# Output projection by three products of rounded high and low words, in place of f32 products

## What was changed

The weight of the projection is split once into a high word (rounded, ScalarE) and a low word (the rest, VectorE), and each tile of `y` likewise, two tiles ahead of its use; `project` makes three products (high by high, high by low, low by high) in place of each f32 product. The high words of the weight lie where the slots of `ring` lie, so the first four slots of expert 0 are loaded after the projection. `y_high(i + 2)` follows the copies of `route(i)` in ScalarE's order, and `y_low(i + 2)` stands between `ffn_norm(i)` and `take_logits(i - 1)` in VectorE's. Some semaphores are merged.

```diff
@@ -81,6 +81,8 @@
             return ctx.enter_context(nc.semaphore(name))
 
 
+        with ExitStack() as ahead:
+            wo_hi = ahead.enter_context(nc.sbuf_tensor("wo_hi", [P, KD, D], F32R))
         ring = sb("ring", [P, RAW * SLOT])
         km = sb("km", [P, 2, MEM])
         vm = sb("vm", [P, 2, MEM])
...
@@ -116,6 +118,10 @@
 
         def sb_early(name, shape, dt=F32):
             return early.enter_context(nc.sbuf_tensor(name, shape, dt))
+        with ExitStack() as ahead:
+            y_words = ahead.enter_context(nc.sbuf_tensor("y_words", [P, 2, 2, KD, P], F32R))
+            ahead.enter_context(nc.sbuf_tensor("below_wo_lo", [P, 2048], F32))
+            wo_lo = ahead.enter_context(nc.sbuf_tensor("wo_lo", [P, KD, D], F32R))
         work = sb_early("work", [P, 14336])
         uT = sb_early("uT", [P, NCT, S])
         xh = sb_early("xh", [P, NT, D])
...
@@ -416,14 +424,14 @@
             sp.wait_ge(lru_ss, 1)
             sp.wait_ge(yt_out, ytc[-1])
             sp.wait_ge(o_ss, len(items))
-            for s in range(4):
-                load_slot(0, s)
             sp.wait_ge(op_done, 6 * NT)
             for k in range(3):
                 sp.dma_start(b2_sb[k * E:(k + 1) * E, :], b2[0]).then_inc(b2_in, 16)
-            sp.wait_ge(b1_zero, 1)
+            sp.wait_ge(zeroed, 1)
             for half in range(2):
                 sp.dma_start(b1_raw[half * E:(half + 1) * E, :], b1[0]).then_inc(b1_in, 16)
+            for s in range(4):
+                load_slot(0, s)
             sp.wait_ge(ttab_ready, 1)
             for s in range(4, RAW):
                 load_slot(0, s)
...
@@ -723,8 +731,27 @@
                     exps(j + 2)
             take_o(len(items) - 1)
 
-            act_e.wait_ge(grp_ms, 1)
-            act_e.activation(grp[:, 0:24], grp[:, 0:24], ACT.Sqrt).then_inc(grp_root, 1)
+            def y_high(i):
+                if i == 0:
+                    act_e.wait_ge(lru_gained, LT)
+                    act_e.wait_ge(lru_ss, 1)
+                    act_e.wait_ge(yt_out, ytc[-1])
+                elif i >= 2:
+                    act_e.wait_ge(op_done, 6 * (i - 1))
+                for kk, c, n in y_parts:
+                    m = act_e.activation(y_words[:, i % 2, 0, kk:kk + n, :], uT[:, c:c + n, i * P:(i + 1) * P], ACT.Copy)
+                m.then_inc(y_hi, 1)
+
+            act_e.wait_ge(wout_in, 32)
+            act_e.wait_ge(yt_done, len(items))
+            act_e.activation(wo_hi[:, 0, :], w_out_sb[:, 0, :], ACT.Copy).then_inc(wo_h, 1)
+            y_high(0)
+            for kk in range(1, KD):
+                act_e.activation(wo_hi[:, kk, :], w_out_sb[:, kk, :], ACT.Copy).then_inc(wo_h, 1)
+                if kk == 2:
+                    act_e.wait_ge(grp_ms, 1)
+                    act_e.activation(grp[:, 0:24], grp[:, 0:24], ACT.Sqrt).then_inc(grp_root, 1)
+            y_high(1)
 
             for i in range(NT):
                 act_e.wait_ge(op_out, 6 * i + 6)
...
@@ -739,6 +766,8 @@
                         act_e.wait_ge(lg_done, i - 1)
                     act_e.activation(xrT[i % 2][:, 4 * m:4 * m + 4, :],
                                      ps[:, 6, :].rearrange("p (a b) -> p a b", a=4), ACT.Copy).then_inc(xt_out, 1)
+                if i + 2 < NT:
+                    y_high(i + 2)
 
             def take_xhi(n, g, bank):
...
@@ -1090,16 +1119,25 @@
             pe.wait_ge(yt_out, ytc[-1])
             pe.wait_ge(rt_in, 16 * NRT)
 
+            def three(acc, hi, lo, whi, wlo, first, last, shared=False):
+
+                pe.matmul(acc, hi, whi, start=first, stop=False, skip_group_check=shared)
+                pe.matmul(acc, hi, wlo, start=False, stop=False, skip_group_check=shared)
+                return pe.matmul(acc, lo, whi, start=False, stop=last, skip_group_check=shared)
+
             def project(i):
                 kk = 0
                 for g, tiles in enumerate(groups):
                     for half in range(2):
                         if i:
                             pe.wait_ge(op_out, 6 * (i - 1) + 2 * g + half + 1)
-                        for n, c in enumerate(tiles):
-                            m = pe.matmul(ps[:, 2 * g + half, :], uT[:, c, i * P:(i + 1) * P],
-                                          w_out_sb[:, kk + n, half * HALF:(half + 1) * HALF],
-                                          start=n == 0, stop=n == len(tiles) - 1)
+                        pe.wait_ge(y_lo, i + 1)
+                        for n in range(len(tiles)):
+                            if i == 0 and half == 0:
+                                pe.wait_ge(wo_l, kk + n + 1)
+                            hi, lo = (y_words[:, i % 2, w, kk + n, :] for w in range(2))
+                            whi, wlo = (w[:, kk + n, half * HALF:(half + 1) * HALF] for w in (wo_hi, wo_lo))
+                            m = three(ps[:, 2 * g + half, :], hi, lo, whi, wlo, n == 0, n == len(tiles) - 1)
                         m.then_inc(op_done, 1)
                     kk += len(tiles)
...
@@ -1189,12 +1227,6 @@
                     m = pe.transpose(ps[:, bank + k // 4, k % 4 * P:(k % 4 + 1) * P], xg[:, g, k * P:(k + 1) * P],
                                      ident[:, :])
                 m.then_inc(xgt_done[g], 1)
-
-            def three(acc, hi, lo, whi, wlo, first, last, shared=False):
-
-                pe.matmul(acc, hi, whi, start=first, stop=False, skip_group_check=shared)
-                pe.matmul(acc, hi, wlo, start=False, stop=False, skip_group_check=shared)
-                return pe.matmul(acc, lo, whi, start=False, stop=last, skip_group_check=shared)
 
             pe.wait_ge(xg_in, 32)
             transpose_x(0, 6)
...
@@ -1581,6 +1613,18 @@
             sso = st[:, 96:112].rearrange("p (b two) -> p two b", two=2)
             link(dve.tensor_scalar(grp[:, 8:16], sso[:, 0, :], 1.0 / DL, EPS, ALU.mult, ALU.add))
             dve.tensor_scalar(grp[:, 16:24], sso[:, 1, :], 1.0 / (NM * DH), EPS, ALU.mult, ALU.add).then_inc(grp_ms, 1)
+            def y_low(i):
+                dve.wait_ge(y_hi, i + 1)
+                for kk, c, n in y_parts:
+                    m = dve.tensor_tensor(y_words[:, i % 2, 1, kk:kk + n, :], uT[:, c:c + n, i * P:(i + 1) * P],
+                                          y_words[:, i % 2, 0, kk:kk + n, :].bitcast(F32), ALU.subtract)
+                m.then_inc(y_lo, 1)
+
+            y_low(0)
+            for kk in range(KD):
+                dve.wait_ge(wo_h, kk + 1)
+                dve.tensor_tensor(wo_lo[:, kk, :], w_out_sb[:, kk, :], wo_hi[:, kk, :].bitcast(F32), ALU.subtract).then_inc(wo_l, 1)
+            y_low(1)
             dve.wait_ge(grp_root, 1)
             link(dve.reciprocal(grp[:, 0:24], grp[:, 0:24]))
...
@@ -1636,6 +1680,8 @@
                 if i < NT:
                     residual(i)
                     ffn_norm(i)
+                    if i + 2 < NT:
+                        y_low(i + 2)
                 if i >= 1:
                     take_logits(i - 1)
                     choose(i - 1)
```

More of the change, by code:

```diff
@@ L258, in hymba_layer @@
         w_used, y_half = sem("w_used"), sem("y_half")
-        b1_in, b1_zero, b1_plus, b1_hi, b1_lo, sel_ready, b1_turned = map(
-            sem, "b1_in b1_zero b1_plus b1_hi b1_lo sel_ready b1_turned".split())
+        b1_in, b1_plus, b1_hi, b1_lo, sel_ready, b1_turned = map(
+            sem, "b1_in b1_plus b1_hi b1_lo sel_ready b1_turned".split())
         onehot_ready, ids_done, idx_ready, idxcur_ready, gate_copied = map(
@@ L269, in hymba_layer @@
              "ahi_ready alo_ready combined xgt_done xhi_ready xlo_ready").split())
-        vec_ps, vec_ready, lam_in, lam_exp, gw_in, rroot_ready, spread, lru_gained, kz_zero = map(
-            sem, "vec_ps vec_ready lam_in lam_exp gw_in rroot_ready spread lru_gained kz_zero".split())
+        vec_ps, vec_ready, lam_exp, gw_in, rroot_ready, spread, lru_gained, kz_zero = map(
+            sem, "vec_ps vec_ready lam_exp gw_in rroot_ready spread lru_gained kz_zero".split())
         zeroed, moe_step = sem("zeroed"), sem("moe_step")
+        y_hi, y_lo, wo_h, wo_l = map(sem, "y_hi y_lo wo_h wo_l".split())
+        y_parts = ((0, LRU, LT), (3, Q, LT), (6, QM, 2))
         b2_hi, b2_lo, g_hi, g_lo = map(sem, "b2_hi b2_lo g_hi g_lo".split())
@@ L513, in _ @@
             po.wait_ge(op_done, 6 * NT)
-            po.memset(b1_raw, 0.0).then_inc(b1_zero, 1)
+            po.memset(b1_raw, 0.0).then_inc(zeroed, 1)
             for i in range(2):
@@ L533, in gather_x @@
             def gather_x():
-                po.wait_ge(zeroed, 2)
+                po.wait_ge(zeroed, 3)
                 for g in range(2):
@@ L551, in _ @@
             po.memset(no_index[:, :], 0).then_inc(zeroed, 1)
-            po.wait_ge(zeroed, 5)
+            po.wait_ge(zeroed, 6)
             total = po.value_load(ttab[0:1, TALL:TALL + 1], min_val=1, max_val=NPASS)
@@ L602, in _ @@
             root_of_mean(0)
-            act_e.wait_ge(lam_in, 1)
+            act_e.wait_ge(vec_ready, 1)
```

(6 more changed lines are left out.)

## What the kernel has to compute

```python
y = jnp.concatenate([rms_norm(y_lru, g_out_lru[l]),
                     rms_norm(y_swa, g_out_swa[l]),
                     rms_norm(y_mem, g_out_mem[l])], axis=-1)
h = h + y @ w_out[l]                       # 1024x1024 @ 1024x1024
h = h + moe(rms_norm(h, g_ffn[l]), w_router[l], b_router[l], w1[l], b1[l], w2[l], b2[l])
```

## The kernel as it stood

| what | value |
|---|---|
| time, median of three runs | 2243.44 us (2241.97 to 2243.7) |
| the profiled execution | 2241.86 us, span 2240.1 us |
| PE, DVE, ACT busy over the span | 96%, 64%, 51% |
| share of L1100 (`project`) on the chain that ended last | 5% |
| `project`, one tile on the chain | 15.51 us (four tiles) or 13.81 us (two tiles); the first two stand together |
| L1598, DVE: residual add of 128x512 | 0.751 us mean |
| L1726, DVE: low word of 128x1024 | 1.219 us mean |
| L813, ACT: high word of 128x1024 | 1.123 us mean |
| first high word of expert 0, ACT L751 | starts at 541.57 us |

### Its profile

The page is one execution under the profiler, slowest core; times in us unless marked ns, Lnnn a source line. Parts: engine busy times, 40 slices in busy tenths (PEclk is TensorE's granted clock), DMA queues, the critical chain, the costliest instruction groups (busy, mean ns, idle before and its releaser), DMA issues.

```text
span 2240.1 us, 34998 instructions
## 1 busy us (share of the span) xinstructions
PE 2150.4 (96%) x11358; PEld 1678.0 (75%) x11359; DVE 1430.3 (64%) x2243; ACT 1141.7 (51%) x1581; POOL 212.9 (10%) x204
## 2 busy tenths in 40 slices
PE   6999988997799999999999999999999999999997
PEld 4443777444579977887797888887779888897895
DVE  3242574445776668668767676778886667667665
ACT  3241353114464466557655555556765555555545
POOL 2000200002110111010101010110100110101001
PEclk9999997998899999999999999999999999999998
DMA  7000401101896579868959586868997667658556
GB/s 260 1 0 19 160 1 63 42 28 49 302 360 218 189 254 367 310 228 321 366 185 331 182 312 203 300 214 300 360 349 270 205 205 285 200 179 317 190 191 219
DMA packets 203286, 477.90 MB, mean 213 GB/s; under 512 B 14775, under 2 KB 20983, under 8 KB 203184
## 3 DMA queue, kind: packets, MB, share of 16 engines
q1 hardware_dynamic: 185758, 438.21, 54.0%
q0 software_dynamic: 17424, 39.17, 7.3%
q10 hardware_dynamic: 66, 0.02, 0.0%
HBM read 468.99 MB, written 32.11 MB: 224 GB/s over the span
## 4 chain that ended last, share of the span: by engine, by line
PE 84%; DMA 7%; issue 3%; DVE 3%; ACT 2%; POOLq 1%; POOL 0%; ACTq 0%; SPq 0%; DVEq 0%
PE ps L1195 18%; PE ps L1197 18%; PE ps L1196 18%; PE ps L946 7%; PE ps L1308 6%; PE ps L1100 5%; DMA out<-y,idx_cur 3%; DMA xg<-token_rows,idx_next 3%; PE ps L1189 2%; PE ps L1051 1%; PE ps L1019 1%; PE ps L1238 1%; PE ps L1258 1%; PE ps L942 1%; DMA uT<-in_w_mem_kv 1%
## 5 line engine op out<-in xcount | busy, mean ns | idle before, releaser
L813 ACT ACTIVATE w_hi<-ring 128x1024 fp32r<-128x1024 f32 x692 | 745.0, 1123 | 470.9 <-PE ps L1197 393.4
L1726 DVE TENSOR_TENSOR w_lo<-ring,w_hi 128x1024 fp32r<-128x1024 f32 x694 | 818.6, 1219 | 207.1 <-ACT w_hi L813 206.8
L1195 PE MATMUL ps<-xT,w_hi 128*128 128x256 f32 x1248 | 354.2, 284 | 0.0
L1197 PE MATMUL ps<-xT,w_lo 128*128 128x256 f32 x1248 | 353.2, 283 | 0.0
L1196 PE MATMUL ps<-xT,w_hi 128*128 128x256 f32 x1248 | 353.2, 283 | 0.0
L1195 PE MATMUL ps<-w_hi,xT 128*128 128x512 f32 x816 | 323.6, 397 | 15.8 <-issue 12.2
L1196 PE MATMUL ps<-w_lo,xT 128*128 128x512 f32 x816 | 320.2, 392 | 0.0
L1197 PE MATMUL ps<-w_hi,xT 128*128 128x512 f32 x816 | 319.9, 392 | 0.0
L1196 PEld LDWEIGHTS ps<-xT,w_hi 128*128 128x128 f32 x1248 | 239.5, 192 | 0.5
L1195 PEld LDWEIGHTS ps<-xT,w_hi 128*128 128x128 f32 x1248 | 239.4, 192 | 0.5
L1197 PEld LDWEIGHTS ps<-xT,w_lo 128*128 128x128 f32 x1248 | 239.4, 192 | 0.0
(11 more groups left out here) (284 smaller groups left out, 2431.8 us busy)
## 6 DMA issues: line engine op xcount, KB each, us to landing
ring<-in_w SPq DMA_DIRECT2D x390, 1024.0 KB, 7.4
xh<-in_x SPq DMA_DIRECT2D x4, 2048.0 KB, 15.6
work<-in_w_out SPq DMA_DIRECT2D x1, 4096.0 KB, 12.8
token_rows<-uT POOLq DMA_DIRECT2D x8, 512.0 KB, 2.9
out<-xh SPq DMA_DIRECT2D x8, 512.0 KB, 8.8
work<-in_w_in SPq DMA_DIRECT2D x2, 1536.0 KB, 17.9
uT<-in_w_mem_kv SPq DMA_DIRECT2D x1, 2048.0 KB, 14.1
ring<-in_w_in SPq DMA_DIRECT2D x1, 1536.0 KB, 16.9
```

The lines of the kernel that those rows point to most:

```text
L813: act_e.activation(hi, raw, ACT.Copy).then_inc(hi_ready, counted(h, whole))
L1195: pe.matmul(acc, hi, whi, start=first, stop=False, skip_group_check=shared)
L1197: return pe.matmul(acc, lo, whi, start=False, stop=last, skip_group_check=shared)
L1726: return dve.tensor_tensor(lo, x, hi.bitcast(F32), ALU.subtract)
```

## Forecast, written ahead of the run

TensorE was taken to bound the projection and routing stretch: six tiles 125.2 against 116.3 us, 8.9 slower, the start 3 earlier, late slots 1.5, so 7.4 slower, 2250.8 us. It predicted 2250 us, between 2240 and 2259.

## Measured

Change in run time: +0.63%.

The changed kernel takes 2256.51 us (median of 7 runs, 2249.95 to 2260.99) against 2241.99 us of the kernel before beside it (7 runs): ratio 1.0063, 95% interval 1.005 to 1.0076. It is slower, by 14.5 us between the medians. The profiled execution has a span of 2254.2 us, 14.1 more than before.

The account below looks back on a forecast made before the run.

Parts of the forecast that it names:

- the side: Sign for the whole kernel: slower, given a chance of 0.62, against same 0.26 and faster 0.12.
- The gap: Routing between projections, six tiles: words, logits taking, choice and first residual make it 8.6 us in place of 4.44.
- The projection: Each of six tiles: 48 products at 0.23 us, 11.0 us at 2.4 GHz, 12.7 with the 1.2 GHz start.
- The start: Before the six tiles: VectorE paces; projection 1 begins near 397 and ends near 409, 3 us earlier than 411.70.
- The slots: Behind the projection: the first slots land late, given 1.5 us.
- The way to the other side: Projections wholly at 2.4 GHz, slots free: 19.6 us a tile, 17.0 the first, 2239 us in all; faster 0.12.
- The sum: Whole kernel: six tiles, start and slots together make it 7.4 us slower, 2250.8 us.

## Afterwards

### Why the prediction had the side and the gaps right, and the size too small

**Main cause.** The change made the kernel 14.5 us slower (2256.51 against 2241.99 us, ratio 1.0063, interval 1.005 to 1.0076) because the high and low words of the tile two ahead were made inside each tile's routing, where TensorE waited for them. ScalarE's order put the high words (1.24 us) behind the routing's copies, and VectorE's order put taking the logits, choosing and the residual behind the low words (1.36 us). Over the six tiles behind the first pair, the gap between two projections (from the first transpose of a routing to the next projection's first product) rose from 4.44 us to about 8.7 in five of them and 5.66 in the first. With the high words alone moved ahead of the routing the kernel took 2230.73 us, 25.8 less than the changed kernel and 0.5% less than the kernel before (ratio 0.995, interval 0.9932 to 0.9967); the stretch of these six tiles fell from 128.82 to 105.00 us, the 104.97 of a kernel that made no words for these tiles at all. So it is the place of the words, not their work, and not the products. With only the low words moved, behind logits and choice, the kernel took 2243.53 us and the six tiles 115.41: VectorE's order is a part of the loss only as long as the high words come late.

**The gap** was forecast as 8.6 us a tile and 6.0 for the first, 49.0 in all; the trace has 49.29. The size was right, but not all that it was made of. The forecast let VectorE's choice and residual end it; in the trace the next logits on TensorE end it in five of the six tiles. They could start only when VectorE, behind the low words, had taken the old logits out of their bank, and they took about 3.5 us where the kernel before took 1.97: behind those 3.40 us of idle TensorE the granted clock was 0.50, which is 1.2 GHz, and 16 short products and their weight loads went at that pace. The two ways end about half a microsecond apart, so the right size owes something to luck.

**The projection** was forecast as 12.7 us a tile: 48 products at 0.23 us and 1.7 us for a start at 1.2 GHz. It was 13.26 in the mean (12.57 to 13.89), so the forecast was 3.3 us too low over six tiles. This is the largest term that was mis-sized. The products ran 0.233 us apart at full clock, so 48 take 11.2 us and not 11.0; the slow start took the other 2.1 us in place of 1.7, a figure carried over from the f32 products (the difference between the longer and the shorter projections of the kernel before). In the slowest start 12 products in a row ran 0.43 us apart before the pace became 0.23. What sets the length of this start stays open. It does not simply grow with the gap: projections were 12.8 us behind gaps of 4.4 to 5.0 us (high words moved), 13.5 behind 5.7 (low words moved) and 13.26 behind 5.7 to 8.8 (the changed kernel). The gain of the products stood all the same: projections fell from 14.94 us in the mean to 13.26, 10.1 us over six tiles, and to 12.8 with the high words moved ahead. On the f32 product the Trainium skill, page "FP8 and Floating Point Precision", section "TensorE Precision Notes", states "True FP32: 4 passes through PE array". The trace roughly agrees: one f32 128x512 product took two records of 0.43 us at full clock, 3.7 times the 0.233 us of a rounded one.

**The start** was forecast 3 us shorter and was 2.0 shorter (28.29 against 30.29 us from the end of TensorE's sums of squares of the LRU group, 48 products of one column, to routing 0). The forecast let VectorE pace it, with the second projection beginning as soon as VectorE had made the words and a first residual. In the trace VectorE had done so at about 397.1 us, but TensorE was still in the first projection, which it had begun at 386.88; the second began at 399.86. So TensorE paced the start: 96 products without a wait, 24.3 us. The forecast did not add these up. Its sum also let the second projection take about 12 us, where its own 12.7 would have left 2 us of the 3; it took 11.3.

In the profiled executions 1.5 us more stood ahead of all changed work. The change does not explain it, and it is no more than what this stretch varies by: four profiled kernels with the same code up to there reached its end between 376.8 and 386.1 us.

**The slots** of the first expert's weights, loaded late, were forecast at 1.5 us, as a guess; the trace has 2.5. The kernel before with only these four slots loaded late shows 53.09 us from the last routing to the first product of the experts' loop in place of 50.48, because the first high word of expert 0 stood behind a load of 7.75 us. Its time in whole, ratio 1.0009 (0.9995 to 1.0023), is too near to 1 to show it by itself.

**The way to the other side**, projections wholly at 2.4 GHz, did not come: the granted clock over the six tiles was 0.81, lower than the 0.94 of before. The idle time in the routings is a part of that; without it, with the high words moved, the clock was 0.89.

**The sum** of 7.4 us became 13.0 by these terms, with 3.3 of projection, 0.3 of gap, 1.0 of start and 1.0 of slots; the 1.5 us ahead of the changed work and -0.4 in the experts' loop make it the 14.1 between the profiled spans. 2250 was forecast and 2256.5 measured, inside the range of 2240 to 2259. All four terms missed to the same side.

### What to carry to other kernels

When a change puts work on engines that are half idle, read where in each engine's program order it stands: here 2.6 us a tile of work on ScalarE and VectorE cost nothing ahead of the routing's copies, and some 24 us over six tiles behind them. Two engines that wait for each other's place in order (the words behind the copies, the logits behind the words) make a chain that no busy share shows; write the order of one steady tile down with the measured pieces, and move the piece that waits for nothing up to where its input is ready. Here a stall of TensorE was paid twice, once as 3.40 us of idle time and once as some 1.6 us more for the logits behind it.

### What the hardware showed

The rounded 128x512 products ran 0.233 us apart at full clock (by the changed kernel's timeline 34 starts from 466.13 to 473.82 us, 7.69 / 33, at a granted clock of 1.00), and one f32 record of the same shape took 0.43, two for a product. So three rounded products take 0.70 us against 0.86, a fifth less. At a granted clock of 0.50, 1.2 GHz, a rounded product took 0.43 us.

The clock reached down into a routing: behind 3.40 us of idle TensorE the sixteen products of the logits took 3.4 to 3.6 us, and behind the 0.69 us that TensorE waits there in the kernel before, 1.97. The wait right before them is not all of it: behind the same 0.69 us they took 2.77 us in the first of the changed kernel's six tiles (granted clock 0.68), and 1.97 to 2.56 with the high words moved.
